# The sample group's transposes moved from the TensorE to the DMA, in a two-layer decoder step on eight cores

### What is the reference?

```python
def layer(x, past_pool, start_pos, norm_g, w_in, w_pool, pool_scale, v_norm_g, w_s, b_s, w_out):
    h = rmsnorm(x, norm_g)
    proj = jnp.einsum('btd,de->bte', h, w_in)          # 1024 -> 2560: a_in, a_gate, u, v, b_gate
    ctx = jnp.concatenate([past_pool, a_in], axis=1)
    a_out = pool_mix(ctx, ...) * jax.nn.silu(a_gate)   # trailing means, minus the token, times w_pool
    vn = rmsnorm(v, v_norm_g)                          # per head of 128
    b_out = chunk_mix(u, vn, w_s, b_s) * jax.nn.silu(b_gate)
    y = x + jnp.einsum('bte,ed->btd', jnp.concatenate([a_out, b_out], -1), w_out)
    return y, new_pool, new_v

for l in range(DEPTH):                                 # DEPTH = 2
    yp, ... = layer(yp, empty_past, 0, ...)            # prompt: (8, 2048, 1024)
    ys, ... = layer(ys, state_pool[l], PAST_LEN, ...)  # sample: (128, 1, 1024)
y_prompt, y_sample = rmsnorm(yp, final_norm_g), rmsnorm(ys, final_norm_g)
```

### What does the change do?

The function that transposes sample rows now issues one DMA transpose from ScalarE's queue in place of 8 (or 4) TensorE transposes and a VectorE copy out of PSUM. The norm weights, which that copy multiplied in, become a VectorE operation in place at "v" of the following item. The sample group's output projection moves from behind output tile 2 to behind output tile 3.

```diff
-        def transpose_s(src, srcb, q, nk, dst, dstb, l=None):
-            pt, ptb = bankT.alloc()
-
-            def f(h):
-                r = None
-                for k in range(nk):
-                    r = h.transpose(out=pt[:, k * NS:(k + 1) * NS], in_=src[:, k * 128:(k + 1) * 128],
-                                    identity=ident[Q[q], 32 * q:32 * q + NS])
-                return r
-            S.emit(PE, f, reads=[srcb, buf("ident")], writes=[ptb])
-            pv = pt[:, 0:nk * NS].rearrange("p (k t) -> p k t", k=nk)
-            if l is None:
-                S.emit(DVE, lambda h: h.tensor_copy(out=dst, in_=pv), reads=[ptb], writes=[dstb])
-            else:
-                S.emit(DVE, lambda h: h.tensor_tensor(out=dst, in0=pv, in1=gT[:, l, :].unsqueeze(2).broadcast_to([128, 8, NS]),
-                                                      op=ALU.mult), reads=[ptb, buf(f"gT{l}")], writes=[dstb])
+        def transpose_s(src, srcb, dst, dstb):
+
+            S.emit(ACT, lambda h: h.dma_start_transpose(out=dst, in_=src), reads=[srcb], writes=[dstb], dma=f"ts{nxt_ctr('ts')}")
+
+        def s_gain(l):
+            S.emit(DVE, lambda h: h.tensor_tensor(out=hTs[:, :, :], in0=hTs[:, :, :],
+                                                  in1=gT[:, l, :].unsqueeze(2).broadcast_to([128, 8, NS]), op=ALU.mult),
+                   reads=[buf("hTs"), buf(f"gT{l}")], writes=[buf("hTs")])
...
         def s_tr(l):
-            transpose_s(hbs, buf("hbs"), 1, 8, hTs[:, :, :], buf("hTs"), l)
+            transpose_s(hbs, buf("hbs"), hTs[:, :, :], buf("hTs"))
...
         def s_tr_ds():
-            transpose_s(ds_s, buf("ds_s"), 3, 4, dsT[:, :, :], buf("dsT"))
+            transpose_s(ds_s, buf("ds_s"), dsT[:, :, :], buf("dsT"))
...
         def s_mix(l):
-            transpose_s(mixs, buf("mixs"), 2, 8, mixTs[:, :, :], buf("mixTs"))
+            transpose_s(mixs, buf("mixs"), mixTs[:, :, :], buf("mixTs"))
...
             if n in (2, 4):
                 l = n // 2 - 1
+                hk["v"] = [lambda: s_gain(l)]
                 hk["ag"] = [lambda: s_proj(l), lambda: s_v(l), lambda: s_a(l), lambda: s_gate(l, 0), lambda: s_gate(l, 1)]
                 hk["bg"] = [lambda: s_u(l), lambda: s_v2(l)]
                 hk["h1"] = [s_tr_ds]
                 hk["h2"] = [lambda: s_u2(l)]
                 if l == 0:
-                    hk["v"] = [lambda: load_wout(1, deps=stage_ops)]
+                    hk["v"] += [lambda: load_wout(1, deps=stage_ops)]
                 hk["h3"] = [lambda: s_pool(l)]
                 hk["o1"] = [lambda: s_mix(l)]
-                hk["o2"] = [lambda: s_out(l)]
+                hk["o3"] = [lambda: s_out(l)]
```

More of the change, by code:

```diff
@@ L291, in buf @@
             return B[name]
-        ctr = {"c": 0, "c4": 0, "ok": 0, "dk": 0}
+        ctr = {"c": 0, "c4": 0, "ok": 0, "dk": 0, "ts": 0}
         def nxt_ctr(k):
```

### What does the profiler show before the change?

One profiled execution on the slowest core, in us unless ns is written; L12 is line 12 of the kernel. 1 busy time (PEld: TensorE's weight loads), 2 busy tenths in 40 slices (PEclk: granted clock), 3 DMA queues, 4 the chain that ended last, 5 costly groups with the idle time before them and its releaser, 6 DMA issues.

```text
span 451.4 us, 7826 instructions; the slowest of 8 cores (448.9 to 451.4 us)
## 1 busy us (share of the span) xinstructions
PE 426.8 (95%) x2375; PEld 196.4 (44%) x2375; DVE 298.6 (66%) x643; ACT 176.7 (39%) x298; POOL 155.0 (34%) x248
## 2 busy tenths in 40 slices
PE   2888989999999999999999999999999999999991
PEld 1333435444444444444444444444444444444441
DVE  2767546676984677867487666677656654877644
ACT  3434134374123824249133751137312651433244
POOL 8364001710035453651047282171004310470043
PEclk9999999999999999999999999999999999999997
DMA  7999999991609814640538004010040004320013
GB/s 194 174 172 165 204 258 201 175 165 26 96 10 169 146 32 114 203 127 1 71 115 273 11 7 93 1 31 3 1 94 1 1 1 80 119 106 5 1 55 133
DMA packets 35833, 43.28 MB, mean 96 GB/s; under 512 B 27256, under 2 KB 27888, under 8 KB 34224
## 3 DMA queue, kind: packets, MB, share of 16 engines
q0 software_dynamic: 4288, 20.45, 24.4%
q1 hardware_dynamic: 5296, 14.88, 10.8%
q10 hardware_dynamic: 26208, 7.45, 8.9%
HBM read 42.19 MB, written 10.09 MB: 116 GB/s over the span
## 4 chain that ended last, share of the span: by engine, by line
PE 84%; DMA 6%; POOL 3%; ACT 2%; issue 2%; DVE 2%; another core or an unknown queue 0%; ACTq 0%; DVEq 0%; POOLq 0%
PE pF L546 56%; PE pF L1094 22%; DMA win<-win_h 6%; PE pF L1061 2%; PE pF L1023 1%; ACT vscr L836 1%; PE pT L576 1%; DVE xg L1103 1%; POOL win L323 1%; PE pF L576 1%; PE pF L1052 1%; ACT hT L884 0%; POOL smp L723 0%; POOL vnf L723 0%; PE pT L513 0%
## 5 line engine op out<-in xcount | busy, mean ns | idle before, releaser
L546 PE MATMUL pF<-hT,win 128*128 128x512 bf16 x1024 | 231.5, 379 | 3.2 <-DMA win<-win_h 2.4
L546 PEld LDWEIGHTS pF<-hT,win 128*128 128x128 bf16 x1024 | 98.5, 98 | 119.4 <-issue 6.3
L1094 PE MATMUL pF<-wout,mix 128*128 128x512 bf16 (+1 forms) x520 | 113.5, 376 | 1.8 <-DMA wout<-wout_h 1.7
L1094 PEld LDWEIGHTS pF<-wout,mix 128*128 128x128 bf16 x520 | 50.0, 98 | 60.6 <-issue 3.8
L1103 DVE TENSOR_TENSOR xg<-pF,xg 128x512 f32<-128x512 f32 (+1 forms) x65 | 43.1, 678 | 29.9 <-PE pF L1094 29.5
L546 PE MATMUL pF<-win,hT 128*128 128x512 bf16 x256 | 57.0, 379 | 0.1
L454 POOL TENSOR_SCALAR ssx<-ssx 128x1 f32<-128x1 f32 (+3 forms) x24 | 9.7, 404 | 137.1 <-ACT vscr L491 129.1
L491 ACT ACTIVATE vscr<-xg 128x1024 bf16<-128x1024 f32 x40 | 42.2, 1056 | 36.5 <-DVE xg L1103 24.0
L503 ACT ACTIVATE hb<-xg,ssx 128x1024 bf16<-128x1024 f32 x28 | 30.7, 1141 | 59.4 <-PE pF L1094 55.6
L632 ACT ACTIVATE vscr<-pF 128x512 f32<-128x512 f32 x32 | 19.1, 597 | 69.8 <-PE pF L546 52.8
L454 POOL TENSOR_SCALAR ss<-ss 128x4 f32<-128x4 f32 (+1 forms) x34 | 10.4, 307 | 95.9 <-DVE ss L635 95.3
(11 more groups left out here) (115 smaller groups left out, 344.8 us busy)
## 6 DMA issues: line engine op xcount, KB each, us to landing
win<-win_h POOLq DMA_DIRECT2D x8, 1024.0 KB, 48.5
y<-xg SPq DMA_DIRECT2D x12, 512.0 KB, 3.1
xg<-x SPq DMA_DIRECT2D x9, 512.0 KB, 4.9
wout<-wout_h POOLq DMA_DIRECT2D x4, 1024.0 KB, 33.8
xg<-x POOLq DMA_DIRECT2D x7, 512.0 KB, 49.3
win<-win_h POOLq DMA_DIRECT2D x4, 256.0 KB, 13.2
win<-win_h POOLq DMA_DIRECT2D x2, 512.0 KB, 20.0
y<-hT SPq DMA_DIRECT2D x4, 256.0 KB, 2.1
```

The costliest lines, as they stand in the source:

```text
L546: r = h.matmul(out=out_ap, lhsT=lhsT(k), rhs=rhs(k), start=(k == 0), stop=(k == 7))
L1094: r = h.matmul(out=pf[:, 0:w], lhsT=mix[:, k, i * 128:(i + 1) * 128], rhs=wout[l][:, hf, k, c0:c0 + w], start=(k == 0), stop=(k == 7))
```

### How fast was the old version?

| | |
|---|---|
| time, median of 3 (lowest to highest) | 452.1 us (451.95 to 452.25) |
| profiled execution: own time; span of its slowest core | 452.96 us; 451.4 us |
| TensorE busy (PE) | 426.8 us, 95% of the span |
| VectorE (DVE), ScalarE (ACT), GpSimd (POOL) busy | 298.6, 176.7, 155.0 us |
| chain of work that ended last: PE; DMA; POOL; ACT; issue; DVE | 84%; 6%; 3%; 2%; 2%; 2% |
| granted TensorE clock, cores 0 to 7 | 0.989 to 0.995 of full speed |

### Faster or slower?

New time over old: 0.9955, so close to no change.

The changed kernel takes 450.37 us (median of 6) against 452.02 us of the kernel before (median of 6): 1.65 us less. The ratio is 0.9955, with a 95% interval of 0.9938 to 0.9973, that is 1.2 to 2.8 us faster, 2.0 us in the middle.

A forecast was written before the change was run, and what follows sets the result against it. TensorE, busy 95% of the span, was taken to bound the kernel. Removing six transpose groups saves 0.77 us a layer, 1.5 us for both, and a little more: forecast 450.4 us, 1.7 below, within 449.4 to 452.4.

The forecast's parts named there:

- a little more: TensorE's stream at the six transpose groups: unsized extra gain beyond 1.5 us if switching shapes costs time before the recorded start.
- the sum: Six transpose groups leaving TensorE's stream: 0.19 us pooled, 0.29 mixed, 0.29 normalised; 0.77 us a layer, 1.5 us for both.
- the other side: Pooled rows' DMA transpose lands at 5.1 us or worse; TensorE waits 2 us in each layer, about 454 us; slower 0.14.
- those places: Where ScalarE's queue issues the new DMA transposes: ScalarE only issues and is taken to be waiting there anyway; no size given.

The follow-up runs named there:

- the doubled groups: The kernel before with plain DMA copies for the prompt's rows, each of the six groups of TensorE transposes run twice in place: 453.49 us, ratio to the kernel before 1.0024.

### Why was the prediction right?

The main cause: 40 small transposes, in six groups, left the stream of TensorE, which bounds the kernel and runs there almost without a break. A kernel like the one before, but with plain DMA copies for the prompt's rows, took 452.09 us; with the transposes left out of it, and VectorE's copies, the place of the output projection and everything else kept, it took 450.01 us, and TensorE's steps from item to item (from the first bias products of one group of rows and layer to those of the next) became those of the changed kernel to 0.02 us, 2.15 us shorter in sum. The change itself went from 452.02 to 450.37 us.

- **What bounds.** The prediction said that TensorE bounds the kernel at 95% busy and that time taken out of its stream comes off the end. This was shown: of the steps 2 to 7 only the four that held transposes became shorter, and the two after them kept their length (50.53 and 51.2 us). That TensorE runs there without a break does not hold in the fifth item, as told below.
- **The size of the gain.** The prediction took 0.19 us for the group of four and 0.29 for each group of eight, 0.77 a layer and 1.5 us in all, from the recorded start of a group to the start of the next instruction, and allowed "a little more if the switch between shapes costs anything before the start that is recorded". That term was mis-sized: the groups cost 0.28 and 0.39 us, 1.07 a layer and 2.15 us in all, and the allowance of "a little more" stands for 0.6 us. The difference of about 0.1 us a group lies ahead of its recorded start. From the eight projections before the group of four to the next instruction it is 1.73 us without transposes; with them it is 1.82 us to the group's record and 0.19 more to the next instruction. Likewise the 32 matmuls ahead of a group of eight take 7.0 us to its record, where 64 unbroken ones take 13.8, 6.9 for each 32.
- **A wait that was not in the sum.** In the fifth item of the kernel before, TensorE waited up to 0.6 us for GpSimd to finish the pooled rows (0.54 us idle on the worst core). The prediction read the same rows only in the third item, where they are ready in time. With the DMA the wait moves to ScalarE's queue, and the fifth step is 52.71 us on every core instead of 53.47 to 53.99. The lateness comes from the prompt's DMA transposes, whose issues hold ScalarE's queue for 6.7 us in the item before: with plain copies in their place (2.7 us) the rows were ready 1.0 to 1.6 us sooner and TensorE did not wait. Why the third item is spared was not followed up.
- **The latency that comes in.** The prediction gave the pooled rows' DMA 1.5 us to spare and named, as the other side, a late landing at about 454 us. The DMA transposes landed in 2.2 to 3.1 us, with 1.5 us to spare for the pooled rows in the third item of the profiled core and 0.7 on the tightest core. The kernel with the transposes left out, which waits for no DMA of these rows, has the same steps, so nothing was lost there. That ScalarE only waits at those places anyway was assumed; for the pooled rows it holds: the issue takes up to 2.0 us of its queue, and the next work there starts 3.9 us or more after it.
- **VectorE and the moved projection.** The prediction counted both as nothing, and so they are: the run that kept the copies and the old place had the full gain.
- **The time.** The direction and the mechanism were right; that the forecast of 450.4 us met 450.37 so closely is luck. Its sum had 1.5 us where TensorE's steps lost 2.2 to 2.7, and the difference of the median times, 1.65, is itself uncertain (1.2 to 2.8). The time is that of the slowest core, and TensorE's start differs by up to 4 us from core to core, so the times alone could not tell 1.5 from 2.2 us. The steps could, and so could the mean span of the eight cores, which fell by 2.4 us.

### What carries over to other kernels?

Where one engine is busy without a break, price a small group of instructions in its stream by the step between the same two neighbours with and without it, not from its own recorded start: here 0.28 us against 0.19. Much of that price is per group: by an estimate from 0.19 us a group and 0.025 a transpose, halving a group of eight would save 0.10 of its 0.39 us, while moving it whole to a path that has slack saves all of it, even when that path takes 2.2 to 3.1 us for what took 0.3 to 0.4 us. An instruction in a bounding engine's order that needs a side engine's result also carries that engine's lateness, so look at every place where it occurs, and on more than one core.

### What did the runs show of the hardware?

A group of 16-row transposes among 512-column matmuls cost about 0.19 us for the group and 0.025 us for each transpose, although each is recorded with 0.164 to 0.178 us. The Trainium skill, "TensorE: Matmul & The Clock Gate", section "Wait — 56ns, not 53.3ns?", says that starts of small matmuls never come closer than about 25 ns; the doubled groups agree, with 0.21 us for eight more and 0.09 for four more, read to 0.01 us.

A DMA transpose of 16 rows landed 2.2 to 3.1 us after its issue, little sooner than one of 128 rows (3.0 to 6.0 us over the eight cores of the kernel before), and held ScalarE's queue for 1.1 to 2.0 us. Those of 128 rows held it for 1.2 to 2.5 us each, plain copies of the same size for 0.6 to 0.7.

The Trainium skill, "VectorE: DVE Perf Modes", section "Rules for kernel authors", advises TensorE for a transpose of 128x128 if PSUM will do as the destination. No run here moves one of that size. For these groups of 16-row transposes the measurement decides the other way: TensorE is the faster path for a group by itself (0.28 to 0.39 us of its time against 2.2 to 3.1 us to landing), and the slower choice for the kernel, by 1.65 us in the median times, because it is the engine that bounds it.
